# Linear attention on one core: outputs over three PSUM banks in signalled halves, another order of the rounds, and half of the sample states in other buffers

### Which function is being tuned?

```python
def gla_chunked(q, k, v, log_a, s0, chunk):          # 4 heads, DK=128, DV=256, chunk=64
    b = jnp.cumsum(r(log_a), axis=2); b_last = b[:, :, -1:]
    qe, ke, kd = q*jnp.exp(b), k*jnp.exp(-b), k*jnp.exp(b_last - b)
    o_intra = where(causal, qe @ ke.T, 0) @ v
    def step(S, xs):
        o = oi_c + qe_c @ S
        S = S * dec_c[..., None] + kd_c.T @ v_c       # new_state_gla is an output too
        return S, o
...
o_g = rmsnorm(o_g, gla_out_norm_g).reshape(B, T, H_G * DV_G) * jax.nn.silu(g_out)

def mem_attend(q, mk, mv):                            # mk, mv of the prompt, or cache_mem_k, cache_mem_v of a sample
    prob = softmax(einsum('bthd,bmhd->bhtm', q, mk) * HD_M ** -0.5)
    return einsum('bhtm,bmhd->bthd', prob, mv)
...
merged = sum over branches of sigmoid(gate) * (o_branch @ W_branch)
```

### What was edited?

The outputs of linear attention get a bank of their own choice out of three (3, 4, 5), and each half of the heads is signalled by itself; the scores move from bank 3 to bank 2. The order of the loop changes on TensorE and VectorE: `norms(n)` stands ahead of `masked(n+1)` and the round `2n`, and the round `2n-1` stands ahead of `outputs(n)`. The odd states move to the narrow slots; they are loaded first, when the narrow projections are over, and updated and stored first. In the memory stage the first sample's keys are transposed ahead of the last projected item's transposition, and the prompt's logits are taken after the odd samples' cache logits.

```diff
-        state_s = [cut(region_r, 16 * (b % 2) + 4 * (b // 2), HG * DV)...
+        state_s = [cut((region_r, region_t)[b % 2], 4 * (b // 2), HG * DV)...
+        def o_part(n, h):
+            return ps[3 + (2 * n + h // 2 + 2) % 3][:, (h % 2) * DV:(h % 2 + 1) * DV]
# SyncE
-            for e in range(2):
-                sp.wait_ge(states_ok, HG * (e + 1))
+            for n, e in enumerate((1, 0)):
+                sp.wait_ge(states_ok, 4 * (n + 1))
                 for p in range(B // 2):
                     b = 2 * p + e
                     sp.dma_start(o["state_s"][0, b]..., state_s[b]).then_inc(st_out[e], 16)
+            sp.wait_ge(st_out[1], 16 * B // 2)
             merge_job(0, U_MERGE[0])
# TensorE, the loop
                 if n + 1 < NT:
                     decays(n + 1)
                 if n:
+                    pe.wait_ge(states_ok, 2 * n - 1)
+                    update_s(2 * n - 1)
+                outputs(n, 0)
+                if n:
                     update(n)
-                outputs(n)
-                for j, r in enumerate(ROUNDS[n]):
-                    if j == 1 and n:
-                        gla_transposes(n - 1)
-                    if j == 1:
-                        scores(n + 1)
-                    if j:
-                        pe.wait_ge(states_ok, r)
-                    elif n:
-                        pe.wait_ge(state_ok, n)
-                    update_s(r)
-            gla_transposes(NT - 2)
-            pe.wait_ge(og_ok, NT - 1)
+                outputs(n, 1)
+                if n:
+                    gla_transposes(n - 1)
+                if n + 1 < NT:
+                    if n:
+                        pe.wait_ge(state_ok, n)
+                    update_s(2 * n)
+                    scores(n + 1)
# VectorE, the loop
-                if n:
-                    norms(n - 1)
-                    updated(n)
                 if n + 1 < NT:
                     decayed_q(n + 1)
-                for j, r in enumerate(ROUNDS[n]):
-                    if j == 1 and n:
-                        gla_gated(n - 1)
-                    if j == 1:
-                        masked(n + 1)
-                    updated_s(r)
-            gla_gated(NT - 2)
-            norms(NT - 1)
+                if n:
+                    updated_s(2 * n - 1)
+                    updated(n)
+                    gla_gated(n - 1)
+                norms(n)
+                if n + 1 < NT:
+                    masked(n + 1)
+                    updated_s(2 * n)
# GpSimd
             def states_in(e):
-                pool.wait_ge(n_full, last_item[e] + 1)
+                if e:
+                    for s in range(4):
+                        pool.wait_ge(t_full[s], U_MERGE[0])
+                else:
+                    pool.wait_ge(n_full, last_item[0] + 1)
...
+            states_in(1)
             states_in(0)
             decayed_k(0)
-            states_in(1)
# TensorE, the memory stage (ScalarE and VectorE in the same order)
-            project(("mk", "mv", "qm"))
+            project(("mk", "mv", "qm"), before_last=lambda: cache_transposes(0))
             mem_logits(0)
-            for b in range(B):
+            for b in range(1, B):
                 cache_transposes(b)
-                if b in (2, 4, 6):
-                    mem_transposes(b // 2 - 1)
-                if b == 7:
-                    mem_transposes(3)
-                if b:
-                    cache_logits(b - 1)
-                if b in (1, 3, 5):
-                    mem_logits((b + 1) // 2)
+                if b in (3, 5, 7):
+                    mem_transposes((b - 3) // 2)
+                cache_logits(b - 1)
+                if b in (2, 4, 6):
+                    mem_logits(b // 2)
             cache_logits(B - 1)
+            mem_transposes(3)
# VectorE there
-            mem_max(0)
             for b in range(B):
                 ...                                   # two evictions of sample b's keys
-                if b % 2 == 0:
-                    mem_normal(b // 2)
-                elif b < 7:
-                    mem_max((b + 1) // 2)
+                if b % 2:
+                    mem_max(b // 2)
+                elif b:
+                    mem_normal(b // 2 - 1)
+            mem_normal(NTP - 1)
```

More of the change, by code:

```diff
@@ L179, in build @@
         qem = cut(arena, 76, 2 * HG * P).rearrange("p (e h y t) -> p e h y t", e=2, h=HG, y=B // 2)
-        state_s = [cut(region_r, 16 * (b % 2) + 4 * (b // 2), HG * DV).rearrange("p (h v) -> p h v", h=HG) for b in range(B)]
+        state_s = [cut((region_r, region_t)[b % 2], 4 * (b // 2), HG * DV).rearrange("p (h v) -> p h v", h=HG) for b in range(B)]
         kdm = [la[:, NTP, :], mix[:, 2 * HG * DV:2 * HG * DV + BANK]]
@@ L371, in build @@
         s_tiles = [NT - 1] + list(range(NTP))
-        ROUNDS = [[r for r in (2 * n, 2 * n + 1) if r < 2 * HG] for n in range(NT)]
         om_bank = (0, 1, 4, 5)
@@ L377, in round_of @@
         def round_of(r):
-            e, hp, pp = r // 4, r // 2 % 2, r % 2
+            e, hp, pp = 1 - r // 4, r // 2 % 2, r % 2
             return [(e, 2 * pp + q, 2 * hp + j) for j in range(2) for q in range(2)]
         def oT_bank(n):
-            return 6 if n == NT - 1 else 0
+            return {NT - 2: (6, 7), NT - 1: (0, 2)}.get(n, (0, 1))
+        def o_part(n, h):
+            return ps[3 + (2 * n + h // 2 + 2) % 3][:, (h % 2) * DV:(h % 2 + 1) * DV]
         block = ctx.enter_context(nc.Block())
@@ L430, in _ @@
                     sp.dma_start(o["state_s"][0, b].rearrange("h k v -> k h v"), state_s[b]).then_inc(st_out[e], 16)
+            sp.wait_ge(st_out[1], 16 * B // 2)
             merge_job(0, U_MERGE[0])
-            for e in range(2):
-                sp.wait_ge(st_out[e], 16 * B // 2)
+            sp.wait_ge(st_out[0], 16 * B // 2)
             for f in range(2, 8):
@@ L594, in item_transposes, with project @@
                 last.then_inc(qT_full, 1)
-            def project(kinds, hooks={}):
+            def project(kinds, hooks={}, before_last=None):
                 lag = None
@@ L615, in project @@
                     lag = n if n in normed else None
+                if lag is not None and before_last is not None:
+                    before_last()
                 if lag is not None:
@@ L686, in decays @@
                     pe.wait_ge(kdf_ok, n)
-                    pe.wait_ge(kd_ok, n)
                 if n >= 3:
@@ L693, in decays @@
                 mm(ps[1][:, :], suf, la[:, t, :], start=True, stop=True).then_inc(suf_full, 1)
+                if n:
+                    pe.wait_ge(attm_ok, n)
                 for h in range(HG):
@@ L702, in scores @@
                 pe.wait_ge(ke_ok, KE + n + 1)
+                pe.wait_ge(kd_ok, n + 1)
                 q = qe[n % 2]
@@ L705, in scores @@
                     pe.wait_ge(kx_ok, KX + n)
-                    pe.wait_ge(attm_ok, n)
                 c0, c1 = slice(0, CHUNK), slice(CHUNK, P)
@@ L709, in scores @@
                     if t == NTP:
-                        last = mm(ps[3][:, h * P:(h + 1) * P], ke[:, h, :], q[:, h, :], start=True, stop=True)
+                        last = mm(ps[2][:, h * P:(h + 1) * P], ke[:, h, :], q[:, h, :], start=True, stop=True)
                     else:
-                        dst = ps[3][:, h * P:(h + 1) * P]
+                        dst = ps[2][:, h * P:(h + 1) * P]
                         mm(dst[c0, c0], ke[:, h, c0], q[:, h, c0], start=True, stop=True)
@@ L721, in update @@
                 pe.wait_ge(kd_ok, n + 1)
-                pe.wait_ge(states_ok, sum(len(r) for r in ROUNDS[0:n]))
+                pe.wait_ge(states_ok, 2 * n)
                 for h in range(HG):
@@ L734, in update_s, with outputs @@
                 last.then_inc(kvs_full, 1)
-            def outputs(n):
+            def outputs(n, half):
                 t = gla_tiles[n]
-                pe.wait_ge(attm_ok, n + 1)
-                if n:
[L741 to L750, removed]
+                if half:
+                    if n:
+                        pe.wait_ge(on_ok, 2 * n - 1)
+                else:
+                    pe.wait_ge(attm_ok, n + 1)
+                    if n >= 2:
+                        pe.wait_ge(on_ok, 2 * (n - 1))
+                        pe.wait_ge(qx_ok, QX + n)
+                        pe.wait_ge(state_ok, n - 1)
+                    if t == NTP:
+                        pe.wait_ge(qem_ok, 2)
+                        for e in range(2):
+                            pe.wait_ge(st_in[e], 16 * B // 2)
+                for h in (2 * half, 2 * half + 1):
+                    dst = o_part(n, h)
                     last = mm(dst, attm[:, h, :], vg[:, t, h * DV:(h + 1) * DV], start=True, stop=n == 1)
@@ L763, in gla_transposes @@
             def gla_transposes(n):
-                pe.wait_ge(on_ok, n + 1)
+                pe.wait_ge(on_ok, 2 * (n + 1))
                 if n + 2 < NT:
                     pe.wait_ge(kdf_ok, n + 3)
-                if n == NT - 1:
```

(53 more changed lines are left out.)

### What did one profiled run look like?

How to read it: one execution, slowest core, us unless ns; L and a number is a source line. 1 busy time by engine, 2 the same in 40 slices (tenths; PEclk the granted TensorE clock), 3 DMA queues, 4 the chain that set the end, 5 groups by cost and what they waited for, 6 DMA issues and landing times.

```text
span 1833.5 us, 17088 instructions
## 1 busy us (share of the span) xinstructions
PE 1579.0 (86%) x6653; PEld 882.0 (48%) x6653; DVE 491.1 (27%) x1446; ACT 305.1 (17%) x695; POOL 110.2 (6%) x176
## 2 busy tenths in 40 slices
PE   3999799998899999978999998789999755877781
PEld 3555455444455544455555445545554353443540
DVE  4207890203510032432101342540110320111013
ACT  3016001211210011133100012540000201101100
POOL 5000000002100000000000101000000010000003
PEclk9898799999899999988999999999999857998986
DMA  9960022011342425124114131001233317999995
GB/s 256 215 194 1 24 57 58 0 46 46 97 130 61 137 88 187 46 92 180 47 49 137 48 119 39 8 0 46 69 124 131 138 56 283 423 421 422 422 421 200
DMA packets 131252, 253.06 MB, mean 138 GB/s; under 512 B 9840, under 2 KB 87664, under 8 KB 116848
## 3 DMA queue, kind: packets, MB, share of 16 engines
q1 hardware_dynamic: 114352, 183.03, 28.0%
q0 software_dynamic: 16832, 69.12, 11.7%
HBM read 214.21 MB, written 37.91 MB: 138 GB/s over the span
## 4 chain that ended last, share of the span: by engine, by line
PE 71%; DMA 12%; DVE 8%; issue 3%; ACT 3%; POOL 1%; SPq 1%; DVEq 0%; ACTq 0%; POOLq 0%
PE ps L610 20%; PE ps L551 9%; PE ps L563 9%; PE ps L573 9%; DMA arena<-slot_rows 9%; PE ps L552 2%; PE ps L574 2%; PE ps L564 2%; PE ps L1068 2%; DVE work_all L1501 2%; PE ps L1047 1%; PE ps L959 1%; PE ps L816 1%; PE ps L1013 1%; PE ps L839 1%
## 5 line engine op out<-in xcount | busy, mean ns | idle before, releaser
L610 PE MATMUL ps<-bulk 128*128 128x512 f32 x848 | 372.4, 596 | 4.5 <-issue 4.5
L610 PEld LDWEIGHTS ps<-bulk 128*128 128x128 f32 x848 | 159.8, 191 | 196.4 <-issue 196.4
L551 PE MATMUL ps<-bulk 128*128 128x512 f32 x384 | 198.6, 599 | 0.8 <-DVE work_all L1521 0.8
L563 PE MATMUL ps<-bulk 128*128 128x512 f32 x384 | 196.7, 594 | 2.7 <-DMA bulk<-in_w_in 2.7
L573 PE MATMUL ps<-arena,bulk 128*128 128x512 f32 x384 | 196.7, 594 | 1.8 <-DVE arena L1559 1.8
L1047 PE MATMUL ps<-bulk,arena 128*64 128x256 f32 x1024 | 116.3, 386 | 6.5 <-DMA bulk<-in_w_exp_gate 5.7
L552 PEld LDWEIGHTS ps<-bulk 128*128 128x128 f32 x384 | 73.5, 192 | 92.9 <-issue 92.9
L574 PEld LDWEIGHTS ps<-arena,bulk 128*128 128x128 f32 x384 | 73.0, 190 | 91.8 <-issue 91.8
L564 PEld LDWEIGHTS ps<-bulk 128*128 128x128 f32 x384 | 73.0, 190 | 91.8 <-issue 91.8
L1047 PEld LDWEIGHTS ps<-bulk,arena 128*64 128x64 f32 x1024 | 82.4, 139 | 46.2 <-issue 19.6
L1068 PE MATMUL ps<-bulk,arena 128*64 128x512 f32 x256 | 74.3, 734 | 10.9 <-ACT arena L1414 10.9
(11 more groups left out here) (338 smaller groups left out, 1609.0 us busy)
## 6 DMA issues: line engine op xcount, KB each, us to landing
bulk<-in_w_exp_gate SPq DMA_DIRECT2D x32, 1024.0 KB, 22.5
bulk<-in_w_exp_up SPq DMA_DIRECT2D x32, 1024.0 KB, 24.6
bulk<-in_w_exp_down SPq DMA_DIRECT2D x32, 1024.0 KB, 22.7
bulk<-in_w_in SPq DMA_DIRECT2D x48, 512.0 KB, 5.2
bulk<-in_w_in SPq DMA_DIRECT2D x7, 2048.0 KB, 10.7
slot_rows<-arena POOLq DMA_DIRECT2D x1, 13056.0 KB, 68.0
bulk<-in_w_mem_kv SPq DMA_DIRECT2D x4, 2048.0 KB, 9.5
arena<-slot_rows SPq DMA_DIRECT2D x16, 512.0 KB, 25.9
```

Of the source, the lines that this page charges most:

```text
L551: mm(ps[b][:, 0:TP], tw[s][:, k, :], hT[:, k, 0:TP], start=k == 0, stop=k == KD - 1)
L563: mm(ps[4 * q + 1][:, 0:TP], tw[2 * q][:, k, :], hT[:, k, 0:TP], start=k == 0, stop=k == KD - 1)
L610: last = mm(ps[4 + n % 2][:, :], lhs[:, k, tok:tok + P], ring[f % 2][:, k, :], start=k == 0, stop=k == KD - 1)
```

### How fast was the old version?

| | |
|---|---|
| time of the profiled execution | 1835.15 us |
| its span | 1833.5 us |
| TensorE (PE) busy | 1579.0 us, 86% |
| VectorE (DVE) busy | 491.1 us, 27% |
| ScalarE (ACT) busy | 305.1 us, 17% |
| mean granted TensorE clock | 0.926 |
| linear attention loop up to the first merge matmul | 425.2 to 509.5 us |
| memory loop, from the last projection to the last values | 781.5 to 876.8 us |

### Did it help?

New time over old: 0.9917, so faster.

The changed kernel takes 1817.91 us (median of four runs, 1817.33 to 1819.9) against 1832.87 us before (four runs, 1831.55 to 1835.23): a ratio of 0.9917, interval 0.9901 to 0.9932, or some 15 us off. The two profiled executions differ by 17.6 us, 1835.15 against 1817.59 us, because the one of before lies 2.3 us above the median of its four runs.

A forecast was written before the change was run, and what follows sets the result against it. TensorE's stream was taken to set the end in both stages. About 3.5 us off in linear attention and 9 us in the memory stage made 12.5 us off 1832.2: 1819.7, given as 1820 us, within 1811 to 1828.

The forecast's parts named there:

- The way to no gain: Norms ahead of rounds lengthen three steps by 4 us each, memory tail eats its gain: about 1833 us; same 0.08, slower 0.04.
- The wait for the states: Linear attention's first outputs: with both state halves loaded early, they start at about 428 instead of 434.0 us, 6 us off.
- The loop's steps: Linear attention's loop: 14.8 us of TensorE work per 17.0 us step, at most 2 us idle; estimated to stay at 17 us.
- The last round in the last step: End of linear attention's loop: the last state round stands behind another step's work, which gives back 2 to 3 us.
- The tail of 14 us behind that round: Before the merge: its weights land 14 us after the last round's end; the new order keeps that tail.
- The first wait of the memory loop: TensorE's wait around the first sample's keys, 792.6 to 798.1, moves into the gap before the last item's transposition: 4 us off.
- three waits behind the maximum: Memory loop: the wait for exponential and eviction comes three times; maximum behind finished evictions saves 3 us each, 9 in all.
- the last prompt tile: End of the memory stage: its exponential, normalization and transposition now stand behind the loop, giving 3 to 4 us back.

### Why was the prediction right, and which of its steps were not?

The kernel went from 1832.9 to 1817.9 us. Two things made it. The odd states were loaded early: with that and the old loop, linear attention went from 96.1 to 87.3 us in the traces. And the memory stage was put in another order with the first sample's keys transposed early, which shortened it from 98.6 to 88.2 us; most of that is the early transposition, since with it alone taken back the stage grew by 6.3 us. The new order of linear attention's loop over three banks, the largest part of the diff, gave nothing that the runs show: with the old loop put back and all else kept, the stage was 1.6 us shorter in its trace and the kernel took 1815.8 us.

The forecast was 1820 us, from 3.5 us off in linear attention and 9 us in the memory stage; the traces show 7.3 and 10.4 us. That the time came so near is in part luck. In linear attention some 8 us of gain and some 4 us of loss were not in the sum, and they partly cancelled; the steps below say where. The way to no gain that the prediction named, three steps longer by 4 us each and nothing won in the memory stage, adds up to about 1841 us by its own terms and not to 1833; neither part of it came.

*The wait for the states, 6 us forecast.* It was 6.2: the first outputs start at 427.97 instead of 434.13 us. Missing from the sum was the clock behind the wait. The same first outputs took 9.1 us at a granted clock of 0.72 before (434.13 to 443.25) and 6.4 us at 1.00 after: 2.8 us more. Together that is 8.9 us, which the run with early loads and the old loop shows. The Trainium skill says in TensorE: Matmul & The Clock Gate, section "HAM oscillation — how this bites in real kernels", that a wait for a DMA between bursts of matmuls, if it is long enough, lets the clock fall, so that the next burst starts at the lower one. The trace agrees, with the 2.8 us just named.

*The loop's steps, forecast to stay at 17 us.* This step failed: they took 15.1 us, from 451.78 to 466.92 and the same again to 482.06. The prediction took a step's 14.8 us of TensorE work as fixed, so that only its 2 us of idle time could go. But those 14.8 us were measured at a granted clock of 0.90: a wait of 1.9 us stood ahead of a step's outputs, and they ran at 0.74 behind it, 6.4 us (465.47 to 471.89). The new order has no such wait there; the outputs took 4.7 us at 1.00, and the 94 matmuls of the step 13.5 us. From the first outputs' end to the outputs of the last full step that is 3.9 us less.

*The last round in the last step, 2 to 3 us back.* It was 4.6 us. From the last full step's outputs to the end of the last round took 13.0 us before (482.42 to 495.37) and 17.6 after (469.64 to 487.21), with a wait of 4.3 us for VectorE in it. That alone is more than the 3.9 us that the faster steps won.

*The tail of 14 us behind that round, forecast to stay.* It was 12.7 us from the round's end to the weights' landing. But TensorE now waits 4.5 us in it instead of 2.7, the granted clock is 0.51 behind that, and the eight gate pairs take 11.1 us instead of 8.9, which the prediction had not counted. When the merge's first weights were sent for ahead of the even states' stores, the stage fell from 88.9 to 82.0 us and the kernel took 1811.6 us.

*The first wait of the memory loop, 4 us forecast.* It was 7.0: the second sample's keys follow the last projected item's end by 9.6 us instead of 16.7. The wait around the first sample's keys, which went, had held 5.5 us. Some 2 us more were not in the sum: before, TensorE waited 4.1 us in the gap ahead of the last item's transposition, and the first logits behind it took 5.58 us at a granted clock of 0.63; with the keys transposed in that gap they took 3.46 us at 1.00. With the early transposition taken back alone the kernel took 1824.7 us.

*The rest of the memory loop: 9 us off for three waits behind the maximum, less 3 to 4 us for the last prompt tile, whose exponential, normalization and transposition now stand behind the loop.* The net was 5.8 us, from the second sample's keys to the values (56.2 to 50.3), so this step was right. The distance between the second and the third of the prompt's logits went from 15.8 to 13.0 us. The last tile cost two waits, of 2.8 and 1.2 us, as forecast; but behind them the values ran slower, 9.52 us for 16 matmuls instead of 7.06, at 0.74 instead of 1.00: 2.4 us back to the stage's end, not in the sum.

Within rounding the terms add up to 7.3 and 10.4 us. The measured medians show 15 us and not 17.7, because the profiled execution of before lies 2.3 us above its median. One trace of each kernel does not settle a stage to better than a few us: the memory stage in its old order took 96.0 us in the trace with linear attention changed and 98.6 us in the kernel before, and linear attention in its new order took 90.3 us there and 88.9 us in the changed kernel.

### What carries over to other kernels?

Price a wait of TensorE with the matmuls behind it: in this kernel waits of 4 to 6 us cost another 2 to 3 us, and a wait that a new order makes can take as much back. Do not take TensorE's busy time in a stretch as fixed, either: read the granted clock beside it, since the same 94 matmuls were busy for 14.8 us at 0.90 and for 13.5 us at 1.00. Before a loop is reordered, look for what its last result releases: here loads stood behind stores in one stream, and only with the loads moved ahead did the new loop come out ahead of the old, by 2.8 us in one trace of each. A load whose buffer is free earlier can be the cheapest gain: 2 MB of states loaded early into other slots gave 8.9 us, about as much as the whole change of the memory stage with 8 to 10.

### What did the runs show of the hardware that was not expected?

A wait of 4.3 us for VectorE was followed by a granted clock of 0.57 up to 486 us and 0.60 for the next six us, and a wait of 4.5 us for the merge weights by 0.51 for the next 4.5 us, while waits of 0.8 to 1.0 us in the same loop left it at 1.00. The length of the last wait does not settle it: in the kernel before, a wait of 1.9 us was followed by 0.74 (465.40 to 471.90 us) and one of 2.7 us by 1.00 (509.50 to 518.40 us). And with the odd states loaded late, waits of 0.8 and 0.9 us were followed by 0.52 (462.40 to 468.80 us), in the same order of the loop that kept 1.00 with the early load.

The same order of the memory loop took 56.2 us at 0.82 in the kernel before and 53.2 us at 0.87 with linear attention changed. Whether what runs ahead of the stage or the single execution makes this difference is not shown, with one trace of each.
